# V rows of a PEER mixer gathered one token at a time and summed in four PE column strips

**Profiler page.** One profiled execution on the slowest core, in us unless ns is written; L12 is line 12 of the kernel. 1 busy time (PEld: TensorE's weight loads), 2 busy tenths in 40 slices (PEclk: granted clock), 3 DMA queues, 4 the chain that ended last, 5 costly groups with the idle time before them and its releaser, 6 DMA issues. The chain is left out here.

```text
span 4837.9 us, 41888 instructions
## 1 busy us (share of the span) xinstructions
PE 3807.5 (79%) x11097; PEld 1876.3 (39%) x11097; DVE 2597.3 (54%) x6451; ACT 984.6 (20%) x2629; POOL 2438.9 (50%) x2407
## 2 busy tenths in 40 slices
PE   3378787899999999877775887666888877777876
PEld 0144543444444554334322354352444333333321
DVE  1114438665666566456651264177767746656643
ACT  0012211343333343211111031011111111111111
POOL 0010000777777777676772000006766777777774
PEclk8688888999999999899887855887999898889888
DMA  9500011999999999999995000228999999999997
GB/s 344 194 6 0 35 48 55 369 395 379 398 390 374 387 389 381 361 386 370 348 403 218 5 0 21 74 70 342 401 398 397 395 409 409 409 409 409 406 409 308
DMA packets 528328, 1390.99 MB, mean 288 GB/s; under 512 B 84978, under 2 KB 195635, under 8 KB 527220
## 3 DMA queue, kind: packets, MB, share of 16 engines
q0 software_dynamic: 331776, 1208.11, 63.8%
q1 hardware_dynamic: 195940, 180.33, 11.7%
q10 hardware_dynamic: 432, 0.44, 0.0%
HBM read 1384.30 MB, written 6.09 MB: 287 GB/s over the span
## 5 line engine op out<-in xcount | busy, mean ns | idle before, releaser
L1949 PE MATMUL bank<-px_rows,px_d 128*128 128x512 f32 (+1 forms) x2304 | 1293.8, 645 | 458.3 <-DMA px_rows<-in_peer_v,px_experts 444.3
L1577 POOL DMA_INDIRECT px_rows<-in_peer_u,px_experts x1152 | 1191.4, 1034 | 691.6 <-issue 332.8
L1577 POOL DMA_INDIRECT px_rows<-in_peer_v,px_experts x1152 | 1195.9, 1038 | 472.2 <-issue 278.3
L1950 PE MATMUL bank<-px_rows,px_d 128*128 128x512 f32 (+1 forms) x2304 | 1245.7, 624 | 0.0
L1611 DVE SCALAR_TENSOR_TENSOR px_rows<-px_rows,bank 128x1024 f32<-128x1024 f32 x576 | 697.5, 1221 | 547.0 <-DMA px_rows<-in_peer_u,px_experts 529.4
L1611 DVE SCALAR_TENSOR_TENSOR px_rows<-px_rows,h 128x1024 f32<-128x1024 f32 x576 | 690.7, 1223 | 312.0 <-DMA px_rows<-in_peer_u,px_experts 305.4
L1949 PEld LDWEIGHTS bank<-px_rows,px_d 128*128 128x128 f32 (+1 forms) x2304 | 427.4, 198 | 1009.3 <-issue 922.8
L1950 PEld LDWEIGHTS bank<-px_rows,px_d 128*128 128x128 f32 (+1 forms) x2304 | 452.1, 196 | 626.5 <-issue 626.5
L1830 ACT ACTIVATE px_d<-ident,px_coef 128x128 f32<-128x128 f32 x1024 | 346.3, 392 | 853.2 <-DVE px_coef L1621 827.0
L1692 DVE TENSOR_REDUCE px_ntop<-bank 128x1 f32<-128x512 f32 (+1 forms) x72 | 46.0, 639 | 266.1 <-PE bank L1972 265.8
L1822 ACT ACTIVATE px_gelus<-px_dots 128x8 f32<-128x8 f32 x144 | 30.0, 208 | 565.3 <-DVE px_rows L1611 564.8
(11 more groups left out here) (372 smaller groups left out, 4352.7 us busy)
## 6 DMA issues: line engine op xcount, KB each, us to landing
mr_w<-in_w_mod SPq DMA_DIRECT2D x24, 2048.0 KB, 20.1
px_room<-in_cache_mla_ckv SPq DMA_DIRECT2D x256, 128.0 KB, 6.6
px_rows<-in_peer_u,px_experts POOLq DMA_INDIRECT x1152, 9.6
px_rows<-in_peer_v,px_experts POOLq DMA_INDIRECT x1152, 10.2
pk_w<-in_peer_w_q SPq DMA_DIRECT2D x32, 512.0 KB, 3.7
px_room<-in_peer_w_q SPq DMA_DIRECT2D x16, 512.0 KB, 11.6
px_kw<-in_peer_w_q SPq DMA_DIRECT2D x16, 512.0 KB, 13.6
mod_prompt<-mod_rows SPq DMA_DIRECT2D x4, 1536.0 KB, 6.2
```

The source lines that it names most:

```text
L1577: pool.indirect_dma_start(row_buf[n % RING][:], None, table, offset(ap=experts[:, slot:slot + 1], axis=0)).then_inc(landed[n % RING], 16)
L1949: pe.matmul(bank[0][0:m, :], d[:, 0:m], v[:, 0:512], start=first, stop=last)
L1950: pe.matmul(bank[1][0:m, :], d[:, 0:m], v[:, 512:D], start=first, stop=last).then_inc(S_vf, 1)
```

**Timings so far.**

- time of the kernel before: 4855.23 us median of 3 runs (4835.59 to 4856.65)
- span of the profiled execution: 4837.9 us
- TensorE busy: 3807.5 us (79%)
- VectorE busy: 2597.3 us (54%)
- ScalarE busy: 984.6 us (20%)
- GpSimd busy: 2438.9 us (50%)
- row gathers (software DMA queue): 2304 of 512 KB, 1208.11 MB, 63.8% of 16 engines' span
- other traffic (first hardware queue): 180.33 MB, 11.7%

**Computes.**

```python
def peer(h, w_q, sub_keys, u_tab, v_tab):
    ...
    experts = jnp.take_along_axis(cand_i, best_pos, axis=-1)
    gates = jax.nn.softmax(best_s, axis=-1).astype(h.dtype)
    ...
    def block(args):
        x_b, e_b, g_b = args
        u = u_tab[e_b]
        act = jax.nn.gelu(jnp.einsum('td,thkd->thk', x_b, u), approximate=False)
        return jnp.einsum('thk,thkd->td', g_b * act, v_tab[e_b])
```

**Patch.** U is gathered and used as before, in groups of four slots. A V slot is now one token: the chosen experts' numbers and the coefficients are transposed on TensorE through a PSUM bank, one indirect DMA brings the 128 V rows of one token to the 128 partitions, and the sum over the partitions is a matmul whose stationary operand is a 128x32 window of a buffer of zeros with the token's weights in one column. Four tokens, one in each of four 32-column strips (32 PSUM partitions each), make a group, whose buffers are released together. Since a tile's first token needs all 128 coefficients of the tile, the V slots run `LAG` = 34 groups, 136 slots, behind the U slots: the first 136 slots issue U gathers only, the last 136 V gathers only. GELU and gate products are made 32 slots at a time. The sample tokens need two strips. Layer 1's copy of the tokens in PSUM is single instead of double. The number of gathers and of V matmuls stays.

```diff
@@ -1411,41 +1411,49 @@
 
     tag = f"px{layer}_"
     s = ExitStack()
-    RG = 8
-    RD = 8
-    KEEP = 4 * RG
+    RG = 4
+    CH = 32
+    STRIP = 32
     ALL = NTP * HK + PAIRED
     GROUPS = ALL // RG
-    PER_TILE = HK // RG
-    DIAG_AT, MIX_AT = 10, 12
+    LAG = HK // RG + 2
+    MIX_AT, ADD_AT = 10, 8
+    END = ALL + LAG * RG + MIX_AT + 1
     ST = NTP * HK - HK
...
-    diag = [sbuf(s, tag + f"d{i}", [P, P]) for i in range(RD)]
-    experts = sbuf(s, tag + "experts", [P, NT * HK], I32)
+    WB = 2
+    weight = [sbuf(s, tag + f"weight{i}", [P, RG, 2 * STRIP - 1]) for i in range(WB)]
+    experts = sbuf(s, tag + "experts", [P, 3 * HK], I32)
+    experts_T = sbuf(s, tag + "experts_T", [P, 3 * P], I32)
     e = sbuf(s, tag + "e", [P, NT, HK])
-    dots = sbuf(s, tag + "dots", [P, KEEP])
-    gelus = sbuf(s, tag + "gelus", [P, KEEP])
-    coef = sbuf(s, tag + "coef", [P, KEEP])
+    dots = sbuf(s, tag + "dots", [P, 2, HK])
+    coef_T = sbuf(s, tag + "coef_T", [P, 2, P])
+    turned = bank[4][:, 0:P]
     esum = sbuf(s, tag + "esum", [P, PH, 1])
...
-    u_th = lambda slot: slot if slot < RG else slot // RG * 2 * RG - RG + slot % RG
-    v_th = lambda slot: (slot // RG + 1) * 2 * RG + slot % RG if slot < ALL - RG else slot + ALL
+    u_th = lambda slot: slot if slot < LAG * RG else (slot // RG * 2 - LAG) * RG + slot % RG
+    v_th = lambda slot: (slot // RG * 2 + LAG + 1) * RG + slot % RG if slot < ALL - LAG * RG else slot + ALL
+    token_of = lambda slot: slot % RG * STRIP + slot % HK // RG if slot < NTP * HK else slot % 2 * STRIP + slot % HK // 2
     landings = lambda n: 16 * (layer * (2 * ALL // RING) + n // RING + 1)
...
+    S_zero, S_turn, S_exT, S_cT = [sem(tag + n) for n in "zeroed turned experts_turned coefs_turned".split()]
...
     tile_of = lambda slot: min(slot // HK, NTP)
-    wide = [psum[:, 2 + 2 * i:4 + 2 * i, :].rearrange("p b n -> p (b n)") for i in range(2)]
+    coefs_at = lambda t: min(HK * (t + 1), ALL) + 4
+    add_at = lambda t: min(HK * (t + 1), ALL) + LAG * RG + ADD_AT
+    experts_turn = lambda t: 1 if t == 0 else 2 * t
+    coefs_turn = lambda t: 2 * t + 3 if t < NTP else 2 * NT
+    wide = psum[:, 2:4, :].rearrange("p b n -> p (b n)")
     S_wide = sem(tag + "h_wide")
...
         @block.gpsimd
         def _(pool):
-            def gather(table, slot, n):
+            def gather(table, row_numbers, n):
                 if n >= RING:
-                    freed, slots = released(n - RING)
-                    pool.wait_ge(freed, slots)
-                pool.indirect_dma_start(row_buf[n % RING][:], None, table, offset(ap=experts[:, slot:slot + 1], axis=0)).then_inc(landed[n % RING], 16)
-
-            def released(n):
-                return (S_uf, u_slot[n] + 1) if n in u_slot else (S_vf, v_slot[n] + 1)
+                    before = n - RING
+                    if before in u_slot:
+                        pool.wait_ge(S_uf, u_slot[before] + 1)
+                    else:
+                        pool.wait_ge(S_vf, v_slot[before] // RG + 1)
+                pool.indirect_dma_start(row_buf[n % RING][:], None, table, offset(ap=row_numbers, axis=0)).then_inc(landed[n % RING], 16)
 
             u_slot = {u_th(slot): slot for slot in range(ALL)}
...
-            for g in range(GROUPS + 1):
+            for i in range(WB):
+                nc.gpsimd.memset(weight[i][:], 0.0).then_inc(S_zero, 1)
+            for g in range(GROUPS + LAG):
                 if g < GROUPS:
-                    if g % PER_TILE == 0:
-                        pool.wait_ge(S_ex, g // PER_TILE + 1)
...
                     for slot in range(g * RG, (g + 1) * RG):
-                        gather(u_tab, slot, u_th(slot))
-                if g >= 1:
-                    for slot in range((g - 1) * RG, g * RG):
-                        gather(v_tab, slot, v_th(slot))
+                        gather(u_tab, experts[:, slot % (3 * HK):slot % (3 * HK) + 1], u_th(slot))
+                if g >= LAG:
+                    v = g - LAG
+                    if v % (HK // RG) == 0:
+                        pool.wait_ge(S_exT, v // (HK // RG) + 1)
+                    for slot in range(v * RG, (v + 1) * RG):
+                        column = tile_of(slot) % 3 * P + token_of(slot)
+                        gather(v_tab, experts_T[:, column:column + 1], v_th(slot))
...
                 u, t = row_buf[u_th(slot) % RING], tile_of(slot)
                 if latent is None and slot % HK == 0:
                     dve.wait_ge(S_wide, t + 1)
-                h = wide[t % 2] if latent is None else h2[:, t, :]
+                if t >= 2 and slot % HK == 0:
+                    dve.wait_ge(S_cT, t - 1)
+                h = wide if latent is None else h2[:, t, :]
                 nc.vector.scalar_tensor_tensor(out=u[:], in0=u[:], scalar=1.0, in1=h, op0=ALU.mult, op1=ALU.mult,
-                                               accum_out=dots[:, slot % KEEP:slot % KEEP + 1]).then_inc(S_uf, 1)
+                                               accum_out=dots[:, t % 2, slot % HK:slot % HK + 1]).then_inc(S_uf, 1)
 
             def coefs(g):
-                t, first = tile_of(g * RG), g * RG % HK
-                cols = slice(g * RG % KEEP, g * RG % KEEP + RG)
+                t, first = tile_of(g * CH), g * CH % HK
+                cols = slice(first, first + CH)
                 dve.wait_ge(S_g, g + 1)
-                if g >= KEEP // RG:
-                    dve.wait_ge(S_d, RG * (g - KEEP // RG + 1))
                 for rows, more in HALVES if t == NTP else [(slice(0, P), 0)]:
-                    last = nc.vector.tensor_tensor(coef[rows, cols], gelus[rows, cols], e[rows, t, first + more:first + more + RG], ALU.mult)
+                    last = nc.vector.tensor_tensor(dots[rows, t % 2, cols], dots[rows, t % 2, cols],
+                                                   e[rows, t, first + more:first + more + CH], ALU.mult)
                 last.then_inc(S_c, 1)
+
+            def turned_experts(t):
+
+                m = P if t < NTP else NS
+                dve.wait_ge(S_turn, experts_turn(t))
+                if t >= 3:
+                    dve.wait_ge(S_vf, HK * (t - 2) // RG)
+                nc.vector.tensor_scalar(experts_T[:, t % 3 * P:t % 3 * P + m], turned[:, 0:m], float(layer * NK * NK), None, ALU.add).then_inc(S_exT, 1)
...
             def add(t, g, rows):
-                dve.wait_ge(S_vf, min(HK * (t + 1), ALL))
+                dve.wait_ge(S_vf, min(HK * (t + 1), ALL) // RG)
...
-            for now in range(ALL + MIX_AT + 1):
+            turned_experts(0)
+            for now in range(END):
...
-                if at == MIX_AT - 1 and 1 <= t <= NTP:
-                    add(t - 1, mod[0][:, 2 * D:3 * D], P)
+                for done in range(NTP):
+                    if now == add_at(done):
+                        add(done, mod[0][:, 2 * D:3 * D], P)
...
+                    if at == 99:
+                        turned_experts(t + 1)
...
             def gelu(g):
-                cols = slice(g * RG % KEEP, g * RG % KEEP + RG)
-                act.wait_ge(S_uf, RG * (g + 1))
-                nc.scalar.activation(gelus[:, cols], dots[:, cols], ACT.Gelu).then_inc(S_g, 1)
-
-            def diagonal(slot):
-                shape = pair if tile_of(slot) == NTP else ident
-                if slot % RG == 0:
-                    act.wait_ge(S_c, slot // RG + 1)
-                if slot >= RD:
-                    act.wait_ge(S_vf, slot - RD + 1)
-                nc.scalar.activation(diag[slot % RD][:, 0:shape.shape[1]], shape[:], ACT.Copy,
-                                     scale=coef[:, slot % KEEP:slot % KEEP + 1]).then_inc(S_d, 1)
+                t, first = tile_of(g * CH), g * CH % HK
+                act.wait_ge(S_uf, CH * (g + 1))
+                nc.scalar.activation(dots[:, t % 2, first:first + CH], dots[:, t % 2, first:first + CH], ACT.Gelu).then_inc(S_g, 1)
...
+            def turned_coefs(t):
+
+                m = P if t < NTP else NS
+                act.wait_ge(S_turn, coefs_turn(t))
+                nc.scalar.copy(coef_T[:, t % 2, 0:m], turned[:, 0:m]).then_inc(S_cT, 1)
+
+            def weights(g):
+                t, first = tile_of(g * RG), g * RG % HK
+                if g == 0:
+                    act.wait_ge(S_zero, WB)
+                if first == 0:
+                    act.wait_ge(S_cT, t + 1)
+                if g >= WB:
+                    act.wait_ge(S_vf, g - WB + 1)
+                columns = coef_T[:, t % 2, :].rearrange("p (i r) -> p i r", i=RG)
+                if t < NTP:
+                    nc.scalar.copy(weight[g % WB][:, :, STRIP - 1], columns[:, :, first // RG]).then_inc(S_w, 1)
+                else:
+                    pairs = weight[g % WB][:].rearrange("p (r i) c -> p i r c", r=2)[:, :, :, STRIP - 1]
+                    nc.scalar.copy(pairs, columns[:, 0:2, first // 2:first // 2 + 2]).then_inc(S_w, 1)
...
             def widen(t):
-                if t >= 2:
```

(149 more changed lines are left out.)

**Estimate beforehand.** The prediction took the gathers on the DMA queues to bound both row stages, VectorE second. Losses of 95 us (layer 1) and 69 us (layer 0), less 12 given back, made about 150 us: 5005 us, range 4930 to 5080.

**Effect.** Slower: a run takes 5.0% more time than it did.

The kernel after takes 5086.85 us (median; 5073.42 to 5099.21) against 4850.62 us of the kernel before on the same chip: a ratio of 1.0496, 95% interval 1.047 to 1.0523. It is about 236 us slower; the profiled executions (5085.1 and 4837.9 us) differ by 247 us.

A forecast was written before the change was run, and what follows sets the result against it.

The forecast's parts named there:

- the sum: Whole kernel: 95 us lost in layer 1 plus 69 in layer 0, less 12 given back, about 150 us slower.
- The gathers bound both row stages, VectorE is second.: Both layers' row stages: DMA engines always busy at 394 to 409 GB/s; VectorE next, at 1.95 to 1.96 us a slot.
- V leaves the first 136 slots, VectorE can't follow the queues, and the bandwidth is not made up.: First 136 slots of each layer: DMA idles 0.70 us a slot in layer 1, 0.51 in layer 0, not recovered later.
- 95 us for layer 1: Layer 1, U-only slots: 1.40 us DMA work against VectorE's 1.95 plus 0.15 us, so 0.70 us idle a slot.
- 69 for layer 0: Layer 0, U-only slots: 1.70 us DMA work against VectorE's 1.96 plus 0.25 us of waits, so 0.51 us a slot.
- Given back: 12 us in layer 0's middle.: Layer 0's middle, 247 slots: TensorE relieved, bandwidth may rise from 394 towards 409 GB/s; at most 25 us, 12 taken.
- The last 136 V slots take 1.28 us each.: Last 136 slots, V gathers only: each still takes 1.28 us, so the lost bandwidth is not made up later.
- It ends on the other side if TensorE paces layer 0 and the strips lift that stage by a tenth.: Layer 0's attention slots: if TensorE paces them and VectorE's U-only phase loses little, about 4800 us; faster had chance 0.08.

**Why the prediction was wrong.**

**The main cause of the slowdown.** I forecast 5005 us (4930 to 5080), slower, and it was 5087 us: 236 us above the kernel before, not 150. Most of it comes from the place of the V matmuls in TensorE's instruction stream, which I had priced at nothing. With the same instructions and only these matmuls four slots earlier (6 instead of 10 slots behind the issue point; "the early order" below, 10 being "the late order") the kernel took 4885.66 us, 46 above the kernel before in the same session. At 10, a group of four U gathers is issued only behind V matmuls that stand 2 slots short of it, and these stand behind attention steps that themselves need VectorE; the fetch's latency (7.0 us, median) then lies open in every group of four slots. GpSimd waited 155.7 us for the V matmuls from 1200 to 1900 us and the queues moved 327 GB/s; with the matmuls earlier it was 22.1 us and 388 GB/s.

**That 5087 lies so near my range is luck.** Two errors of opposite sign met: the order cost 190 us that the sum didn't have, and all else of the change cost 46 us where the sum had 150.

**"The gathers bound both row stages, VectorE is second."** Right for the kernel before and for layer 1 after its first 136 slots (2.60 us a slot after, 2.57 before). Wrong for layer 0 after the change, where nothing was full: VectorE busy 375 of 700 us, TensorE 419, DMA share 0.90 instead of 1.02.

**"V leaves the first 136 slots, VectorE can't follow the queues, and the bandwidth is not made up."** This mechanism was right for layer 1, only in part for layer 0, and its size was far too large. I summed 95 us for layer 1 and 69 for layer 0, less the 12 given back. On the early order the trace has the new form 32 us behind the kernel before in layer 1 and 12 us behind up to layer 1's first slot. Three terms were off. I set a slot in which only U is fetched at 2.10 us in layer 1 and 2.21 in layer 0; it took 1.90 and 1.99 us (27 and 30 us too much in 136 slots). The 0.15 us in the first of them, for gaps between dependent instructions, came from no row, and no run shows it. I charged the last 136 V slots in full, 174 us a layer; but the kernel before also has V gathers left behind its last U slot, so from the last U slot on the new form took only 151 and 152 us longer. And the bandwidth was partly made up: in layer 0's middle the early order took 732 us against 750 before, in layer 1 after slot 136 1118 against 1129. That VectorE bounds these stretches is shown for layer 1: with the products of the first 136 slots halved, on the early order, they took 207 us instead of 259. In layer 0 they took 259 instead of 270, since the attention's matmuls then held VectorE up (67.2 us from 880 to 1100 us, 16.4 with whole products). The whole took 4834.51 us, 51 less.

**"Given back: 12 us in layer 0's middle."** This is the step that failed for the kernel as it stood: not 12 us less, but the middle 128 us longer (878 against 750 us) and the slots behind it 40 us longer. I had read the middle from the DMA share and bandwidth of the kernel before and taken for granted that a ring of 16 buffers stays full whatever the order. It depends on the stream of each engine: how far ahead of VectorE the next U gather can be issued. The group size, the lag and the matmuls' offset were all in the diff, and the count could have been worked out from it: the U group that begins at slot 4g hangs on a V matmul at slot 4g - 2, where before the group of eight at slot 8g hung on one at 8g - 5. The kernel before loses time too when it is robbed of slack: with its matmuls three slots later, 54 us; in groups of four with matmuls at 11 instead of 12, which leaves the same 2 slots, 106 us.

**"The last 136 V slots take 1.28 us each."** Right, at 409 GB/s, but only because the strips' matmuls overlap, which I had left open. With full-width matmuls, on the early order, the tail of layer 0 ran at 281 GB/s, 1.87 us a slot with TensorE busy 95% at full clock, and the kernel took 5135.82 us, 250 more than with strips, 160 of them in the two tails.

**"It ends on the other side if TensorE paces layer 0 and the strips lift that stage by a tenth."** With strips and ample slack the stage gained 2.4% (732 against 750 us): it had been near the queues' limit, 386 GB/s before and 388 then.

**The clock.** The granted clock fell from 0.99 to 0.76 in layer 0's middle. A lower clock by itself did not cost that stage its time: on the early order it was 0.86 and the stage shorter than before, and with full-width matmuls on the late order it was 0.90 and the stage longer still, 4.07 us a slot. In these runs the clock moved with TensorE's load, so its own share at 0.76 is not separated.

**Still open.** With 2 slots of slack in groups of four, layer 0's middle grew by 54 us in the kernel before and by 146 us in the new form (878 against 732 us). What makes the rest, the joint release of four buffers, the lag, or VectorE's tie to the attention's chain, was not separated.

**What to carry to other kernels.**

When engines share a ring of buffers, work out for each fetch which instruction of which stream must have run before it can be issued, and how many steps of the slowest consumer lie between; compare that with the latency from issue to landing. A change of group size or lag moves this number even if all amounts of work stay, and a single placement constant can be worth most of what a change costs (here 190 us of 236). Splitting one operand off by a lag costs the stretch in which the other operand's consumer is alone, minus what the queues make up later: price it by both.

**What the runs showed of the hardware.**

Float32 matmuls in four column strips overlap in fact. These are 16 instructions each, the V work of four slots, in strips (kernel after) and at full width (early order), both at a granted clock of 1.00:

```profile
1489.75 1.92 PE L1993 MATMUL bank<-px_rows,px_weight 128*32 128x512 f32 x16
```

```profile
2605.84 7.13 PE L1994 MATMUL bank<-px_rows,px_weight 128*128 128x512 f32 x16 [0.29 <-ACT px_weight L1867]
```

That is 0.48 us a slot against 1.78, 3.7 times (the ends of matmuls are modelled in the profile). The Trainium skill, "TensorE: Matmul & The Clock Gate", Part 3 on packing small matmuls, gives 2.38 times for three column strips; these runs agree in direction, for four. In the kernel's time the overlap is worth at most the 250 us above.

Gathers of 512 KB in rows of 4 KB reached 409 GB/s in either form: by expert with the tokens on the partitions (kernel before, 3900 to 4100 us), and by token with the experts there (early order, 2480 to 2580 us).

What surprised me most is how sharp the edge of slack is: 8, 6 and 2 slots behind the issue point lie within about 25 us of each other, and 10 lies 176 us above 8.
